# Gated linear attention: masks and level sums for two heads at a time, the second pair's sums on GpSimd

## Chip, cores, metric

The kernel runs on one core of a Trainium2 chip. The metric is the device time of one execution in microseconds (us); the median of three runs of the kernel before is 3550.8 us (3543.39 to 3557.36).

## What is computed

One step of a two-part encoder layer: normalisation and one input projection, then gated linear attention (GLA, 4 heads, keys of 64, values of 128) beside stick-breaking attention (8 heads), then an output projection and an MLP, for 2048 prompt frames and 64 sample frames. The change touches GLA alone, which in the reference is, for a chunk of 64 frames:

```python
def gla_chunk(S, inp):
    q, k, v, la = inp
    b = jnp.cumsum(la, axis=2)
    diff = b[:, :, :, None, :] - b[:, :, None, :, :]
    decay = jnp.exp(jnp.where(causal[None, None, :, :, None], diff, -jnp.inf))
    scores = jnp.einsum('bhtd,bhsd,bhtsd->bhts', q, k, decay)
    o = jnp.einsum('bhts,bhsv->bhtv', scores, v) + jnp.einsum('bhtd,bhdv->bhtv', q * jnp.exp(b), S)
    b_end = b[:, :, -1:, :]
    S_new = jnp.exp(b_end[:, :, 0, :])[..., None] * S + jnp.einsum('bhsd,bhsv->bhdv', k * jnp.exp(b_end - b), v)
    return S_new, o
```

After it the output is normalised per head and multiplied with a gate.

## The kernel before

The phases run one after another, with a barrier between them: projection, GLA, stick-breaking attention, output projection, MLP. All engines' programs and all semaphores are written out by hand.

The GLA phase (`phase_gla`) handles 17 tiles of 128 frames (two chunks each) in a software pipeline of three stages. Slot t does stage 1 of tile t, stage 2 of tile t-1 and stage 3 of tile t-2. Slots 2 to 15 are a hardware loop of two slots a turn; slots 0, 1 and 16 to 18 are written out.

- Stage 1 prepares a tile. GpSimd rounds the log decays `lat` to a high part (`lah`, L970, here "the cast") and subtracts it for the low part (`lal`, L972, "the split"). TensorE transposes queries and keys (L779) and sums the decays by matrices of ones (L785, L786). ScalarE takes exponentials (`ex`, L871). VectorE copies the transposed keys (`qkT`, L942) and multiplies: `kx` (L947), `qx` (L948), `qb` (L949) for each pair of heads, then `ke` (L954).
- Stage 2 attends. TensorE computes for a pair of heads the partial scores of six levels and the diagonal into PSUM (`psc`, L806, L809). VectorE multiplies each head's 512 columns with a mask into `sm` (L898, "the mask"). Then the level sums: for each of the levels 32, 16, 8, 4, 2, 1 the level's 64 columns are added into one half of the last 128 columns of `sm` (L911), six adds a head, each on top of the one before. TensorE multiplies the sums with the values and adds the state's part into `po`, head by head (L817 to L819, "a head"). TensorE also computes the state updates (L796), which VectorE adds into the states `st` (L891).
- Stage 3 normalises. ScalarE squares `po`, VectorE sums the squares (`ss`, L924), GpSimd computes `ms` (L976) and the inverse root `r` (L979), VectorE writes `on` (L930), GpSimd multiplies `on` with the gate into `mo` (L983), and SyncE stores it.

GpSimd's other work is `sgg` (L990), the gate times the norm's weights of tile t-1, in stage 2.

Order in a slot. VectorE: masks of pair 0 (heads 0 and 1), states, `ss`, level sums of pair 0, `on`, masks of pair 1, states, level sums of pair 1, then stage 1 of the next tile. GpSimd: cast, split, `ms`, `r`, `mo`, `sgg`. TensorE: scores of pair 0, state update, scores of pair 1, state update, stage 1, the four heads' outputs.

SyncE loads queries and keys, log decays and the gate (`qk`, `lat`, `sg`, L727) of tile t+1 in slot t, into the buffers that tile t-1 used. So it waits first for `sgg` of tile t-1:

```python
                    sp.wait_ge(s_qb, 2 * t)
                    sp.wait_ge(s_ke, t)
                    stop_at(sp, s_sgg, t, s_pass_sp)
                    h1, p1, t1 = before(h, p, -1)
                    load(h1, p1)
```

The cast of a tile waits until all three loads have landed. In slot 1, SyncE issues after these loads those for the first head of the next phase (`load_first`, tensors `hd_`).

Of the kernel before, what the change touches and what calls it, by code (L numbers as in the profile page):

```python
# [15 lines left out]
ALU = mybir.AluOpType  # L16
# [3 lines left out]
P = 128  # L20
# [14 lines left out]
CHUNK = 64  # L35
LEVELS = (32, 16, 8, 4, 2, 1)
# [48 lines left out]
def stop_at(eng, sem, value, passed):  # L85

    eng.wait_ge(sem, value)
    eng.sem_inc(passed, 1)
# [548 lines left out]
NL = len(LEVELS)  # L637
DCOLS = (NL + 1) * P
SCOLS = NL * CHUNK + P


def right(ap, level):

    return ap.rearrange("p (n a l) -> p n a l", a=2, l=LEVELS[level])[:, :, 1, :]


def phase_gla(nc, gqk, gv, sgate, la, gla_g, state_in, ident, sum_mats, end_mat, score_mask, mix, new_state, pad_values, load_first):


    with Pool(nc, "gl") as m:  # L650
# [4 lines left out]
        mask = m.sb("mask", [P, SCOLS])  # L655
# [27 lines left out]
        psc = m.ps("psc", [P, 2, 512])  # L683
# [5 lines left out]
         s_ua, s_st, s_sc, s_sm, s_lv, s_as, s_lh, s_ll, s_o, s_sq, s_ss, s_ms, s_r, s_on, s_mo) = [m.sem(n) for n in names]  # L689
        s_in, s_v, s_md = m.sems("in", 2), m.sems("v", 2), m.sems("md", 2)  # L690
        s_pass_sp, s_pass_pe, s_pass_pool = m.sem("pass_sp"), m.sem("pass_pe"), m.sem("pass_pool")
        s_am, s_vz, s_hin, s_hv = m.sem("am"), m.sem("vz"), m.sem("hin"), m.sem("hv")
        s_si, s_so, s_sp = m.sem("si"), m.sem("so"), m.sem("sp")
        block = m.block()
# [14 lines left out]
        def before(h, p, n):  # L709

            q = p - n
            h = h + q // 2
            return h, q % 2, h * 2 + q % 2
# [54 lines left out]
        @block.tensor  # L768
        def _(pe):
            pe.wait_ge(s_c, 128)  # L770
            pe.wait_ge(s_am, 2)

            def stage1(h, p):
                t = h * 2 + p
                pe.wait_ge(s_in[p], 48 * (h + 1))
                pe.wait_ge(s_trq, t)
                pe.wait_ge(s_trk, t)
                for c in range(4):
                    mm = pe.transpose(pt[:, c * P:(c + 1) * P], qk[:, p, c * P:(c + 1) * P], idt[:])  # L779
                mm.then_inc(s_tr, 1)  # L780
                pe.wait_ge(s_ll, t + 1)
                for a in range(2):
                    for i, (lo, hi) in enumerate(((0, 512), (512, DCOLS))):
                        pe.wait_ge(s_dx, 4 * t + 2 * a + i - 1 if a or i else 4 * t)
                        pe.matmul(pd[:, i, 0:hi - lo], lah[:, p, a * P:(a + 1) * P], am[:, lo:hi], start=True, stop=False)  # L785
                        pe.matmul(pd[:, i, 0:hi - lo], lal[:, p, a * P:(a + 1) * P], am[:, lo:hi],  # L786
                                  start=False, stop=True).then_inc(s_d, 1)
                pe.wait_ge(s_nx, t)
                pe.matmul(pn[:, 0:256], ae[:], lah[:, p, :], start=True, stop=False)
                pe.matmul(pn[:, 0:256], ae[:], lal[:, p, :], start=False, stop=True).then_inc(s_n, 1)  # L790

            def chunk_update(p, c):
                for hd in range(GLA_HEADS):
                    a, half = hd // 2, slice(64 * (hd % 2), 64 * (hd % 2) + 64)
                    tok = slice(CHUNK * c, CHUNK * c + CHUNK)
                    mm = pe.matmul(pu[half, a * DV:(a + 1) * DV], ke[tok, p, hd * DK:(hd + 1) * DK],  # L796
                                   v[tok, p, hd * DV:(hd + 1) * DV], start=True, stop=True)
                mm.then_inc(s_ua, 1)

            def scores(h, p, t, a):  # L800

                halves = (slice(0, 64), slice(64, 128))
                pe.wait_ge(s_sm, 4 * t + 2 * a)
                for i in range(NL):
                    for e, half in enumerate(halves):
                        pe.matmul(psc[:, e, i * CHUNK:(i + 1) * CHUNK], kx[half, p, a, i, :], right(qx[half, p, a, i, :], i),  # L806
                                  start=True, stop=True)
                for e, half in enumerate(halves):
                    pe.matmul(psc[:, e, NL * CHUNK:SCOLS], qkT[half, p, 2 + a, :], qkT[half, p, a, :],  # L809
                              start=True, stop=True).then_inc(s_sc, 1)  # L810

            def outputs(h, p, t, hd):
                a, half = hd // 2, slice(64 * (hd % 2), 64 * (hd % 2) + 64)
                dst = po[:, hd * DV:(hd + 1) * DV]
                pe.wait_ge(s_as, 4 * t + hd + 1)
                pe.wait_ge(s_o, 4 * t + hd)
                pe.matmul(dst, sm[:, hd, NL * CHUNK:SCOLS], v[:, p, hd * DV:(hd + 1) * DV], start=True, stop=False)  # L817
                pe.matmul(dst, qb[half, p, a, 0:P], st[half, p, 0, a], start=False, stop=False)
                pe.matmul(dst, qb[half, p, a, P:2 * P], st[half, p, 1, a], start=False, stop=True).then_inc(s_o, 1)  # L819

            def slot(h, p, stages, sample):
                if 2 in stages:
                    h1, p1, t = before(h, p, 1)
                    pe.wait_ge(s_kx, 2 * t + 1)
                    pe.wait_ge(s_qx, 2 * t + 1)
                    scores(h1, p1, t, 0)
                    pe.wait_ge(s_v[p1], 16 * (h1 + 1))
                    pe.wait_ge(s_ke, t + 1)
                    stop_at(pe, s_st, 4 * t, s_pass_pe)
                    chunk_update(p1, 0)  # L830
                    pe.wait_ge(s_kx, 2 * t + 2)
                    pe.wait_ge(s_qx, 2 * t + 2)
                    scores(h1, p1, t, 1)
                    stop_at(pe, s_st, 4 * t + 2, s_pass_pe)
                    chunk_update(p1, 1)
                if 1 in stages:
                    stage1(h, p)
                if 2 in stages:
                    pe.wait_ge(s_on, t)
                    pe.wait_ge(s_qb, 2 * t + 2)  # L840
                    if sample:
                        pe.wait_ge(s_si, 16)
                    for hd in range(GLA_HEADS):
                        outputs(h1, p1, t, hd)

            pipeline(pe, slot)
# [31 lines left out]
        def _(dve):  # L878
# [12 lines left out]
                    dve.scalar_tensor_tensor(out=dst, in0=src, scalar=ex[:, p, a, end:end + 1], in1=pu[:, a * DV:(a + 1) * DV],  # L891
                                             op0=ALU.mult, op1=ALU.add).then_inc(s_st, 1)

            def masked(t, hd):
                dve.wait_ge(s_sc, 4 * t + hd + 1)
                if not isinstance(t, int) or t > 0:
                    dve.wait_ge(s_o, 4 * t + hd - 3)
                dve.tensor_tensor(sm[:, hd], psc[:, hd % 2], mask[:], ALU.mult).then_inc(s_sm, 1)  # L898

            def level_sums(t, pair):  # L900

                for i in range(NL):
                    for e in range(2):
                        hd = 2 * pair + e
                        if i == 0:
                            dve.wait_ge(s_sm, 4 * t + hd + 1)
                        else:
                            dve.wait_ge(s_lv, (t * 2 + pair) * 2 * (NL - 1) + 2 * (i - 1) + e + 1)
                        whole = sm[:, hd, NL * CHUNK:SCOLS]
                        part = sm[:, hd, i * CHUNK:(i + 1) * CHUNK].rearrange("p (n l) -> p n l", l=LEVELS[i])  # L910
                        dve.tensor_tensor(right(whole, i), right(whole, i), part, ALU.add).then_inc(s_as if i == NL - 1 else s_lv, 1)  # L911

            def slot(h, p, stages, sample):
                if 2 in stages:
                    h1, p1, t = before(h, p, 1)
                    if sample:
                        dve.wait_ge(s_si, 16)
                    masked(t, 0)
                    masked(t, 1)
                    new_states(h1, p1, t, 0, sample)  # L920
                if 3 in stages:
                    h2, p2, t2 = before(h, p, 2)
# [7 lines left out]
                    dve.tensor_tensor(on[:].rearrange("p (h d) -> p h d", d=DV), po[:].rearrange("p (h d) -> p h d", d=DV),  # L930
                                      r4[:].unsqueeze(2).to_broadcast([P, GLA_HEADS, DV]), ALU.mult).then_inc(s_on, 1)
                if 2 in stages:
                    masked(t, 2)
                    masked(t, 3)
                    dve.wait_ge(s_st, 4 * t + 2)
                    new_states(h1, p1, t, 1, sample)
                    level_sums(t, 1)
                if 1 in stages:
                    t = h * 2 + p
                    dve.wait_ge(s_tr, t + 1)  # L940
# [18 lines left out]
        def _(pool):  # L959
# [4 lines left out]
            def slot(h, p, stages, sample):  # L964
# [8 lines left out]
                if 3 in stages:  # L973
                    h2, p2, t2 = before(h, p, 2)
                    stop_at(pool, s_ss, t2 + 1, s_pass_pool)
                    pool.tensor_scalar(ms4[:], ss4[:], 1.0 / DV, EPS, ALU.mult, ALU.add).then_inc(s_ms, 1)  # L976
                    pool.wait_ge(s_ms, t2 + 1)
                    pool.wait_ge(s_on, t2)
                    pool.tensor_tensor(r4[:], ms4[:], half_pow[:], ALU.pow).then_inc(s_r, 1)  # L979
                if 3 in stages:  # L980
                    pool.wait_ge(s_on, t2 + 1)
                    pool.wait_ge(s_md[p2], 16 * h2)
                    pool.tensor_tensor(mo[:, p2], on[:], sgg[:, p2], ALU.mult).then_inc(s_mo, 1)  # L983
# [860 lines left out]
```

## Time and profile before

| | us |
|---|---|
| median of three runs | 3550.8 |
| lowest, highest | 3543.39, 3557.36 |
| profiled execution, its span | 3553.5 |
| GLA loop, stretch looked at | 757 to 1005 |

The profiled execution's own time is its span, from the first to the last instruction. The page gives busy time, share of the span and the costliest groups of instructions. The views used here are the table of busy time by stretch, the list of a line's instructions, and the timeline, which merges equal instructions that follow one another. Durations of neighbouring VectorE instructions overlap by some 0.07 us, so their costs are read from start to start. "Idle before" is how long the engine did nothing ahead of the instruction, and behind the arrow stands what ended it.

### The profile page before, as it was taken

The page shows a single profiled execution, that of the slowest core. Times are in us where ns is not written, and L with a number is a line of the kernel's source. Part 1 is how long each engine was busy: PE and PEld are TensorE (multiplying, and loading weights), DVE is VectorE, ACT ScalarE, POOL GpSimd, SP SyncE. Part 2 cuts the span into 40 slices and gives each one's busy share as a digit, 9 for nine tenths or more (in the row PEclk, how much of TensorE's full clock was granted, in tenths as well). Part 3 has the DMA queues.
Part 4 walks back from the last instruction along what each step waited for, and adds up shares of the span by engine and source line. Part 5 has one row for each costly group of instructions (what it writes and reads, how often), then busy time and mean ns, then how long its engine had stood idle before and what let it go on. Part 6 is the DMA issues. An engine that isn't in the chain of part 4 may idle for free. (4 is left out here: it accounts for less than half of the span.)

```text
span 3553.5 us, 48415 instructions
## 1 busy us (share of the span) xinstructions
PE 3228.6 (91%) x17416; PEld 2740.7 (77%) x17416; DVE 2017.8 (57%) x2853; ACT 1362.9 (38%) x1711; POOL 581.0 (16%) x379
## 2 busy tenths in 40 slices
PE   6999999979977787877779969999999999999999
PEld 5878777867767676777768758888888888899898
DVE  3545453459979899999933334444444444444444
ACT  3332423112248787788822222222222222222221
POOL 2131313013340000000000022222222222211210
PEclk8999999978869899899989989999999999999999
DMA  4535353342242211122035673335323523242221
GB/s 156 185 132 184 119 177 115 107 128 80 80 114 55 56 37 44 32 55 55 7 108 189 189 258 101 96 95 190 102 97 95 195 94 94 95 143 76 83 83 39
DMA packets 283612, 385.83 MB, mean 109 GB/s; under 512 B 50049, under 2 KB 195730, under 8 KB 280402
## 3 DMA queue, kind: packets, MB, share of 16 engines
q1 hardware_dynamic: 283474, 384.03, 34.6%
q8 instruction: 81, 1.33, 0.2%
q14 instruction: 57, 0.47, 0.0%
HBM read 295.26 MB, written 88.74 MB: 108 GB/s over the span
## 5 line engine op out<-in xcount | busy, mean ns | idle before, releaser
L1710 POOL TENSOR_TENSOR ml_ul<-ml_ur,ml_uh 128x2048 fp32r<-128x2048 f32 x63 | 293.4, 4657 | 1136.0 <-ACT ml_uh L1658 1136.0
L1752 DVE TENSOR_TENSOR ml_ya<-ml_ya,ml_pd 128x1024 f32<-128x1024 f32 x272 | 331.6, 1220 | 259.2 <-PE ml_pd L1630 259.2
L1740 DVE TENSOR_TENSOR ml_r<-ml_r 128x512 f32<-128x512 f32 (+1 forms) x128 | 84.9, 705 | 495.6 <-ACT ml_th L1688 495.6
L1267 DVE TENSOR_TENSOR_SCAN sb_g<-sb_z,sb_g,sb_a 128x639 f32<-128x639 f32 (+7 forms) x200 | 342.4, 1712 | 4.9
L1630 PE MATMUL ml_pd<-ml_dh,ml_th 128*128 128x512 f32 x1088 | 336.4, 390 | 1.6 <-DVE ml_ya L1752 1.6
L1630 PE MATMUL ml_pd<-ml_dl,ml_th 128*128 128x512 f32 x1088 | 335.5, 390 | 0.0
L1630 PE MATMUL ml_pd<-ml_dh,ml_tl 128*128 128x512 f32 x1088 | 335.1, 389 | 0.0
L1156 PE MATMUL sb_z<-hd_kt,hd_qh 128*128 128x512 f32 (+3 forms) x360 | 157.0, 436 | 163.1 <-DVE sb_g L1267 87.4
L1665 ACT ACTIVATE ml_dh<-ml_dr 128x2048 fp32r<-128x2048 f32 x64 | 122.8, 1919 | 473.8 <-PE ml_pd L1630 469.8
L1185 PE MATMUL sb_po<-hd_v,sb_wt 128*128 128x64 f32 x2256 | 303.8, 287 | 0.0
L1185 PEld LDWEIGHTS sb_po<-hd_v,sb_wt 128*128 128x128 f32 x2256 | 293.4, 206 | 3.5
L1682 ACT ACTIVATE ml_r<-ml_pu 128x512 f32<-128x512 f32 (+1 forms) x128 | 78.2, 611 | 536.4 <-PE ml_pu L1616 536.4
L1616 PE MATMUL ml_pu<-ml_xh,ml_uh 128*128 128x512 f32 (+1 forms) x1280 | 264.8, 353 | 21.0 <-DMA ml_xh<-h_t_hi 20.4
L1616 PE MATMUL ml_pu<-ml_xl,ml_uh 128*128 128x512 f32 (+1 forms) x1280 | 264.9, 353 | 1.6 <-DMA ml_xl<-h_t_lo 1.6
L1616 PE MATMUL ml_pu<-ml_xh,ml_ul 128*128 128x512 f32 (+1 forms) x1280 | 263.3, 352 | 0.0
L1616 PEld LDWEIGHTS ml_pu<-ml_xh,ml_uh 128*128 128x128 f32 x1280 | 215.8, 189 | 53.2 <-DMA ml_xh<-h_t_hi 20.8
L1616 PEld LDWEIGHTS ml_pu<-ml_xl,ml_uh 128*128 128x128 f32 x1280 | 215.2, 189 | 32.5 <-DMA ml_xl<-h_t_lo 2.4
L1616 PEld LDWEIGHTS ml_pu<-ml_xh,ml_ul 128*128 128x128 f32 x1280 | 214.5, 188 | 30.1
L1630 PEld LDWEIGHTS ml_pd<-ml_dh,ml_tl 128*128 128x128 f32 x1088 | 204.3, 188 | 43.0
L1630 PEld LDWEIGHTS ml_pd<-ml_dl,ml_th 128*128 128x128 f32 x1088 | 204.2, 188 | 42.8
L1630 PEld LDWEIGHTS ml_pd<-ml_dh,ml_th 128*128 128x128 f32 x1088 | 201.9, 188 | 45.5 <-DVE ml_ya L1752 5.8
L1156 PEld LDWEIGHTS sb_z<-hd_kt,hd_qh 128*128 128x128 f32 x360 | 75.0, 208 | 209.6 <-DVE sb_g L1267 110.7
(168 smaller groups left out, 5702.6 us busy)
## 6 DMA issues: line engine op xcount, KB each, us to landing
ml_ur<-in_w_up SPq DMA_DIRECT2D x64, 1024.0 KB
ml_dr<-in_w_down SPq DMA_DIRECT2D x64, 1024.0 KB, 4.9
pj_wr<-in_w_in SPq DMA_DIRECT2D x48, 1024.0 KB, 5.5
k_t<-pj_stT SPq DMA_DIRECT2D x21, 512.0 KB, 3.2
hd_kt<-k_t SPq DMA_DIRECT2D x8, 1344.0 KB, 9.3
pj_xb<-in_x SPq DMA_DIRECT2D x17, 512.0 KB, 6.6
q_t<-pj_stT SPq DMA_DIRECT2D x17, 512.0 KB, 3.2
hd_qh<-q_t SPq DMA_DIRECT2D x16, 544.0 KB, 12.3
```

What stands on the lines that cost most here:

```text
L1156: pe.matmul(dst, qh[:, p, t * P:(t + 1) * P], keys, start=True, stop=False)
L1185: mm = pe.matmul(po[:, tt % 2, 0:HD], wt[:, place(gi, 4, NGR), c * P:(c + 1) * P], v[:, p, key], start=(first and j == 0 and c == 0), stop ...
L1267: ins = dve.tensor_tensor_scan(g[:, u % 2, n - 2::-1], z[:, u % 2, n - 1:0:-1], a[:, place(u, 3), n - 2::-1], g[:, u % 2, n - 1:n], ALU.ad ...
L1616: mm = pe.matmul(pu[:, f, bank, 0:size], w[:, p, c, f * P:(f + 1) * P], xx[:, b % 2, c, at:at + size], start=(i == 0 and c == 0), stop=(i ...
L1630: mm = pe.matmul(pd[:, q, n * 512:(n + 1) * 512], tt[:, p, f, j * P:(j + 1) * P], w[:, p, f, n * 512:(n + 1) * 512], start=(i == 0 and f = ...
L1665: act.activation(dh[:, p], dr[:], ACT.Copy).then_inc(s_dh, 1)
L1682: act.activation(dst, src, ACT.Relu).then_inc(s_r, 1)
L1710: pool.tensor_tensor(ul[:, p], ur[:], raw(uh[:, p]), ALU.subtract).then_inc(s_ul, 1)
L1740: dve.tensor_tensor(r[:, f, 0:n], r[:, f, 0:n], r[:, f, 0:n], ALU.mult).then_inc(s_sq, 1)
L1752: dve.tensor_tensor(ya[:, j], ya[:, j], pd[:, q], ALU.add).then_inc(s_ya, 1)
```

## The change

The mask of a pair becomes one VectorE instruction for both heads (1024 columns), which waits for both heads' scores. The level sums of a pair become six adds of 2 x 64 columns, where there were twelve of 64. Pair 0's stay on VectorE, in the same place. Pair 1's go to GpSimd, between `r` and `mo`, where the first of them waits for pair 1's mask. Outputs of heads 2 and 3 wait for GpSimd's last add through a semaphore of their own. The buffers stay as they are, and no DMA instruction changes.

```diff
@@ outputs (TensorE)
-                pe.wait_ge(s_as, 4 * t + hd + 1)
+                pe.wait_ge((s_as, s_as2)[hd // 2], t + 1)
@@ VectorE
-            def masked(t, hd):
-                dve.wait_ge(s_sc, 4 * t + hd + 1)
+            def masked(t, pair):
+                dve.wait_ge(s_sc, 4 * t + 2 * pair + 2)
                 if not isinstance(t, int) or t > 0:
-                    dve.wait_ge(s_o, 4 * t + hd - 3)
-                dve.tensor_tensor(sm[:, hd], psc[:, hd % 2], mask[:], ALU.mult).then_inc(s_sm, 1)
+                    dve.wait_ge(s_o, 4 * t + 2 * pair - 2)
+                dve.tensor_tensor(sm[:, 2 * pair:2 * pair + 2], psc[:], mask[:].unsqueeze(1).to_broadcast([P, 2, SCOLS]),
+                                  ALU.mult).then_inc(s_sm, 1)
...
                 for i in range(NL):
-                    for e in range(2):
-                        hd = 2 * pair + e
-                        if i == 0:
-                            dve.wait_ge(s_sm, 4 * t + hd + 1)
-                        else:
-                            dve.wait_ge(s_lv, (t * 2 + pair) * 2 * (NL - 1) + 2 * (i - 1) + e + 1)
-                        whole = sm[:, hd, NL * CHUNK:SCOLS]
-                        part = sm[:, hd, i * CHUNK:(i + 1) * CHUNK].rearrange("p (n l) -> p n l", l=LEVELS[i])
-                        dve.tensor_tensor(right(whole, i), right(whole, i), part, ALU.add).then_inc(s_as if i == NL - 1 else s_lv, 1)
+                    if i == 0:
+                        dve.wait_ge(s_sm, 2 * t + pair + 1)
+                    else:
+                        dve.wait_ge(s_lv, t * (NL - 1) + i)
+                    both = sm[:, 2 * pair:2 * pair + 2]
+                    whole = both[:, :, NL * CHUNK:SCOLS].rearrange("p e (n a l) -> p e n a l", a=2, l=LEVELS[i])[:, :, :, 1, :]
+                    part = both[:, :, i * CHUNK:(i + 1) * CHUNK].rearrange("p e (n l) -> p e n l", l=LEVELS[i])
+                    dve.tensor_tensor(whole, whole, part, ALU.add).then_inc(s_as if i == NL - 1 else s_lv, 1)
...
                 if 2 in stages:
-                    masked(t, 2)
-                    masked(t, 3)
+                    masked(t, 1)
                     dve.wait_ge(s_st, 4 * t + 2)
                     new_states(h1, p1, t, 1, sample)
-                    level_sums(t, 1)
@@ GpSimd, between r and mo
+                if 2 in stages:
+                    _, _, t = before(h, p, 1)
+                    for i in range(NL):
+                        if i == 0:
+                            stop_at(pool, s_sm, 2 * t + 2, s_pass_pool)
+                        else:
+                            pool.wait_ge(s_lv2, t * (NL - 1) + i)
+                        both = sm[:, 2:4]
+                        whole = both[:, :, NL * CHUNK:SCOLS].rearrange("p e (n a l) -> p e n a l", a=2, l=LEVELS[i])[:, :, :, 1, :]
+                        part = both[:, :, i * CHUNK:(i + 1) * CHUNK].rearrange("p e (n l) -> p e n l", l=LEVELS[i])
+                        pool.tensor_tensor(whole, whole, part, ALU.add).then_inc(s_as2 if i == NL - 1 else s_lv2, 1)
```

What stands in a row on GpSimd in one slot of the loop, before (line, operation, result and sources, shape; `gl_` is the phase):

```order
L970 CAST gl_lah<-gl_lat 128x256
L971 REGISTER_ALU
L972 TENSOR_TENSOR gl_lal<-gl_lat,gl_lah 128x256
L87 ISA
L976 TENSOR_SCALAR gl_ms<-gl_ss 128x4
L979 TENSOR_TENSOR gl_r<-gl_ms,gl_half_pow 128x4
L982 REGISTER_ALU
L983 TENSOR_TENSOR gl_mo<-gl_on,gl_sgg 128x512
L987 REGISTER_ALU
L990 TENSOR_TENSOR gl_sgg<-gl_sg,gl_gb 128x512
```

And the piece of that slot after, from `r` to `sgg`, where the L87 row is the wait for the mask:

```order
L977 TENSOR_TENSOR gl_r<-gl_ms,gl_half_pow 128x4
L87 ISA
L988 TENSOR_TENSOR gl_sm<-gl_sm 128x2x2x32
L984 ISA
L988 TENSOR_TENSOR gl_sm<-gl_sm 128x2x4x16
L984 REGISTER_ALU
L988 TENSOR_TENSOR gl_sm<-gl_sm 128x2x8x8
...
L988 TENSOR_TENSOR gl_sm<-gl_sm 128x2x64
L991 REGISTER_ALU
L992 TENSOR_TENSOR gl_mo<-gl_on,gl_sgg 128x512
L996 REGISTER_ALU
L999 TENSOR_TENSOR gl_sgg<-gl_sg,gl_gb 128x512
```

Six adds now stand between `r` and `mo`, and `sgg` behind them.

VectorE in the same slot before, from the last add of pair 1 into stage 1:

```order
L911 TENSOR_TENSOR gl_sm<-gl_sm 128x64
L940 ISA
L942 COPY gl_qkT<-gl_pt 128x256
L945 ISA
L947 TENSOR_TENSOR gl_kx<-gl_ex,gl_qkT 128x768
L948 TENSOR_TENSOR gl_qx<-gl_ex,gl_qkT 128x768
L949 TENSOR_TENSOR gl_qb<-gl_ex,gl_qkT 128x2x64
```

And after, from `on` into stage 1:

```order
L930 TENSOR_TENSOR gl_on<-gl_po,gl_r 128x512
L896 REGISTER_ALU
L899 TENSOR_TENSOR gl_sm<-gl_psc,gl_mask 128x1024
L887 REGISTER_ALU
L892 SCALAR_TENSOR_TENSOR gl_st<-gl_st,gl_ex,gl_pu 128x128
L892 SCALAR_TENSOR_TENSOR gl_st<-gl_st,gl_ex,gl_pu 128x128
L938 ISA
L940 COPY gl_qkT<-gl_pt 128x256
L943 ISA
L945 TENSOR_TENSOR gl_kx<-gl_ex,gl_qkT 128x768
L946 TENSOR_TENSOR gl_qx<-gl_ex,gl_qkT 128x768
L947 TENSOR_TENSOR gl_qb<-gl_ex,gl_qkT 128x2x64
```

The copy and the multiplies of stage 1 now follow the state update directly, and run while GpSimd adds.

## Rows read from the trace of the kernel before

**Rows 1.** The page: its head.
```profile
span 3553.5 us, 48415 instructions
```

**Rows 2.** Busy time by stretch: length, PE, PEld, DVE, ACT, POOL; clock, DMA.
```profile
757.00:1005.00 248.00, 225.80 (x1814) 181.52 (x1814) 228.39 (x703) 53.69 (x112) 87.87 (x94) 0.83 0.31 90
999.00:1009.00 10.00, 7.52 (x24) 5.53 (x24) 4.59 (x17) 0.60 (x1) 2.74 (x4) 0.50 0.08 29
```

**Rows 3.** One line's instructions, 776 to 983 us: ns min/median/max, first and last start.
```profile
L930 DVE TENSOR_TENSOR gl_on<-gl_po,gl_r x15: 690/692/694, 776.3 to 982.4; 128x512 f32<-128x512 f32 x15
```

**Rows 4.** Timeline of VectorE, one slot: start, us, engine, line, operation, count.
```profile
869.93 0.42 DVE L942 COPY gl_qkT<-gl_pt 128x256 f32<-128x256 f32 x1
870.50 0.96 DVE L947 TENSOR_TENSOR gl_kx<-gl_ex,gl_qkT 128x768 f32<-128x768 f32 x1
...
872.24 0.28 DVE L949 TENSOR_TENSOR gl_qb<-gl_ex,gl_qkT 128x128 f32<-128x128 f32 x1
...
873.31 1.15 DVE L948 TENSOR_TENSOR gl_qx<-gl_ex,gl_qkT 128x768 f32<-128x768 f32 x1
874.38 0.81 DVE L949 TENSOR_TENSOR gl_qb<-gl_ex,gl_qkT 128x128 f32<-128x128 f32 x1
...
877.16 0.67 DVE L924 TENSOR_REDUCE gl_ss<-gl_o 128x4 f32<-128x512 f32 x1
877.76 1.71 DVE L911 TENSOR_TENSOR gl_sm<-gl_sm 128x64 f32<-128x64 f32 x12
879.42 0.69 DVE L930 TENSOR_TENSOR gl_on<-gl_po,gl_r 128x512 f32<-128x512 f32 x1
880.02 1.28 DVE L898 TENSOR_TENSOR gl_sm<-gl_psc,gl_mask 128x512 f32<-128x512 f32 x2
...
881.73 2.54 DVE L911 TENSOR_TENSOR gl_sm<-gl_sm 128x64 f32<-128x64 f32 x12
```

**Rows 5.** Timeline of GpSimd: tile 2's cast, then the same slot; idle before in brackets.
```profile
760.18 0.40 POOL L970 CAST gl_lah<-gl_lat 128x256 fp32r<-128x256 f32 x1 [9.61 <-DMA gl_sg<-gate]
...
873.73 1.31 POOL L972 TENSOR_TENSOR gl_lal<-gl_lat,gl_lah 128x256 fp32r<-128x256 f32 x1
878.03 0.26 POOL L976 TENSOR_SCALAR gl_ms<-gl_ss 128x4 f32<-128x4 f32 x1 [2.99 <-DVE gl_ss L924]
878.38 1.01 POOL L979 TENSOR_TENSOR gl_r<-gl_ms,gl_half_pow 128x4 f32<-128x4 f32 x1
880.19 1.28 POOL L983 TENSOR_TENSOR gl_mo<-gl_on,gl_sgg 128x512 f32<-128x512 f32 x1 [0.80 <-DVE gl_on L930]
881.42 1.28 POOL L990 TENSOR_TENSOR gl_sgg<-gl_sg,gl_gb 128x512 f32<-128x512 f32 x1
887.49 0.43 POOL L970 CAST gl_lah<-gl_lat 128x256 fp32r<-128x256 f32 x1 [4.79 <-DMA gl_sg<-gate]
```

**Rows 6.** One line's instructions in the MLP: ns min/median/max, first and last start.
```profile
L1752 DVE TENSOR_TENSOR ml_ya<-ml_ya,ml_pd x272: 1206/1222/1222, 2102.9 to 3548.2; 128x1024 f32<-128x1024 f32 x136
```

**Rows 7.** The same view of GpSimd's cast and split, all tiles.
```profile
L970 POOL CAST gl_lah<-gl_lat x17: 396/483/1234, 746.6 to 976.2; 128x256 fp32r<-128x256 f32 x17
L972 POOL TENSOR_TENSOR gl_lal<-gl_lat,gl_lah x17: 723/987/1320, 747.1 to 976.8; 128x256 fp32r<-128x256 f32 x17
```

**Rows 8.** Timeline of TensorE: scores, two heads' outputs, two heads late in the phase.
```profile
876.87 1.56 PE L806 MATMUL gl_psc<-gl_qx,gl_kx 64*128 64x64 f32 x24 [0.59 <-DVE gl_sm L898]
...
885.94 0.46 PE L817 MATMUL gl_po<-gl_v,gl_sm 128*128 128x128 f32 x2
...
887.19 0.46 PE L817 MATMUL gl_po<-gl_v,gl_sm 128*128 128x128 f32 x2
...
1000.92 0.77 PE L817 MATMUL gl_po<-gl_v,gl_sm 128*128 128x128 f32 x2
...
1002.99 0.77 PE L817 MATMUL gl_po<-gl_v,gl_sm 128*128 128x128 f32 x2 [0.15 <-DVE gl_sm L911]
```

**Rows 9.** Timeline of SyncE's DMA queue: one issue of the next phase's first loads.
```profile
760.49 17.36 SPq L1025 DMA_DIRECT2D hd_v<-in_cache_v  x1
```

More of the change, by code:

```diff
@@ L691, in phase_gla @@
         s_pass_sp, s_pass_pe, s_pass_pool = m.sem("pass_sp"), m.sem("pass_pe"), m.sem("pass_pool")
+        s_lv2, s_as2 = m.sem("lv2"), m.sem("as2")
         s_am, s_vz, s_hin, s_hv = m.sem("am"), m.sem("vz"), m.sem("hin"), m.sem("hv")
@@ L802, in scores @@
                 halves = (slice(0, 64), slice(64, 128))
-                pe.wait_ge(s_sm, 4 * t + 2 * a)
+                pe.wait_ge(s_sm, 2 * t + a)
                 for i in range(NL):
@@ L918, in slot @@
                     masked(t, 0)
-                    masked(t, 1)
                     new_states(h1, p1, t, 0, sample)
```

## The prediction

> **What bounds the kernel now.** The profiled run spans 3553.5 us [rows 1]. Phases follow one another behind barriers, so a change to the GLA phase can win or lose only the length of that phase, and what it takes longer the end comes later. So I read the table by stretch first: over the GLA loop (757 to 1005 us) VectorE is busy for 228.4 of 248 us, TensorE for 225.8 at a mean granted clock of 0.83, GpSimd for 87.9 [rows 2]. VectorE is full, and TensorE only 1% behind it. A slot's length is the distance between two writes of `on`: 15 of them lie between 776.3 and 982.4 us, 206.1 / 14 = 14.72 us [rows 3].
>
> Then the timelines of one slot. VectorE runs without a gap [rows 4]. GpSimd idles 4.79 us before the cast of the next tile and 2.99 us before `ms` [rows 5]. The first is no free time: `sgg` ends at 882.70, SyncE then loads the next tile, and the cast starts when `sg` has landed, at 887.49. So **sgg to cast is 4.79 us of transfer**, and only the 2.99 us ahead of `ms` are slack.
>
> **What the change removes on VectorE.** Pair 1's level sums go: 2.54 us from 881.73. Pair 0's took 1.71, so 0.83 of it is time lost beside GpSimd's `sgg` [rows 4, 5]. Two masks of 512 become one of 1024; a VectorE op on PSUM of that size takes 1.22 us in the MLP [rows 6], against 1.28 for two [rows 4]. Pair 0's twelve adds of 64 elements (1.66 us from start to `on`) become six of 128, each depending on the one before. One takes 0.28 (the `qb` row, 128 elements), and a dependent start comes 0.15 us after its source ended (`qkT` 869.93 + 0.42, `kx` at 870.50) [rows 4]: without that gap 6 x 0.28 = 1.7, with it 6 x 0.43 = 2.6 us. So this half costs 0 to 0.9 us; I take 0.5. Net on VectorE: about -2 us a slot, before what GpSimd's adds cost it.
>
> **What it adds on GpSimd.** No row shows an add of 128 elements there. A subtract of 256 takes 0.72 us at its least and a multiply of 512 1.28 [rows 5, 7]: 2.2 ns an element and 0.16 fixed, so 0.44 us. Bounds are 0.26 (the tiny `ms` op) and 0.72; I take 0.44, being a line through its two nearest neighbours. The dependent gap on GpSimd is 0.09 (`ms` ends 878.29, `r` starts 878.38) [rows 5]. Six steps of about 0.52 make 3.0 us.
>
> **Where they stand.** In program order they are behind `r` and ahead of `mo` and `sgg`. The first waits for pair 1's mask. `mo` waited for `on` alone before. Queued behind the wait are `mo`, `sgg` and, behind `sgg`, SyncE's loads for the next tile; behind those the cast and split of that tile on GpSimd, and behind these, on the same engine, `ms` and `r`, for which VectorE's `on` waits, and pair 1's mask stands behind `on`. That is a ring, once round per slot:
> - `r` done to pair 1's mask done: 0.03 + `on` 0.60 + mask 1.22 = 1.85 us [rows 4 to 6].
> - mask to first add: 0.2, as from `ss` (ends 877.83) to `ms` (878.03) [rows 4, 5].
> - six adds: 3.0 us alone.
> - `mo` and `sgg`: 880.19 to 882.70, 2.51 us [rows 5].
> - `sgg` to cast: 4.79 us.
> - cast and split: 0.40 + 0.08 + 0.72 = 1.20 us alone [rows 7].
> - `ms` and `r`: 878.03 to 879.39, 1.36 us [rows 5].
>
> Alone that is 14.9 us, already 0.2 over today's step. The old ring lacked the mask (1.2), the hop and the adds, and had the 3 us of slack.
>
> **Contention makes it longer.** VectorE's ops with two SBUF inputs and GpSimd's exclude each other: the split at 873.73 came 0.42 us into a `qx` and took 1.31 us [rows 4, 5] instead of 0.72 [rows 7], and the `qb` that came next, at 874.38, took 0.81 instead of 0.28 [rows 4]. An op with a PSUM input does not lose: the masks ran at their pace under `mo` [rows 4, 5]. They take turns, and GpSimd's turn costs VectorE 0.53 us for the split's 256 elements, so 0.28 for 128. After the mask VectorE has the state update and the copy of `qkT`, 1.0 us without two SBUF inputs, then `kx`, `qx`, `qb` twice and `ke`, 4.2 us with. The first two adds fit into the free 1.0 us. Adds 3 to 6 each meet a `kx` or `qx` that has just begun and wait for the rest of its 0.87 us: 0.61, 0.59, 0.79 and 0.59 when I lay them out one after another, 2.6 us in all. With about 0.1 each for `mo`/`sgg` (they meet `qb` and `ke`) and the split, the ring is **14.9 + 2.6 + 0.2 = 17.7 us**; I take 17.6. VectorE itself is blocked by four adds (1.1 us) and `mo` (1.1 us), so of its 2 us nothing is left even where it is not waiting.
>
> The rows show the block ending when the reads do: the adds of pair 0 took 1.71 us with the 1.01 us long `r` (4 elements) beside them [rows 4, 5]. The Trainium skill (SBUF — State Buffer, Who interferes with whom) says that the loser is blocked for the whole instruction; the `r` row disagrees, and by the rule the four adds would hold VectorE 0.16 us longer each, which gives a ring of about 18.1 us and 3603 us by that estimate. The Trainium skill (Perfetto Trace Analysis, Optimizing Scalar/DVE Operations) also doubts that moving work between these two engines helps.
>
> **TensorE** has room in that ring. Heads 2 and 3 of the outputs follow the adds (1.25 us each, 885.94 to 887.19), then scores (1.6 us and some 0.3 for the last product), mask 0, scores again, and pair 1's scores are ready some 3.5 us before the ring asks for the mask. At the lower clock a head takes 2.07 us (1000.92 to 1002.99) [rows 8]; with scores longer in the same ratio, that is +1.6 + 1.2 + 1.2, about that room.
>
> **Sum.** 14 slots, 3 to 16, have a load ahead of them: 14 x (17.6 - 14.72) = 40 us. Start: the loads of tile 2 now come behind slot 1's adds, and the first attention head's loads stand behind them on SyncE's queue. Those held SyncE for 17.36 us in one issue [rows 9]. Tile 2 was cast at 760.18 [rows 5] and now about 771; `on` comes first at 776.3, so that costs nothing. But the head loads shift by some 11 us, to about 790, and tile 3's loads come behind them: about +5 us once. End: +0.3. Total **+45 us**. That is 3598.5 for the profiled run; its span is 2.7 us above the median of the runs, and on the median, 3550.8, it makes **3596 us** (+1.3%).
>
> **Rivals.**
> - *No contention*: the adds slip through while VectorE waits. Ring 14.9: 14 x 0.2 + 5 + 0.3 = +8 us, 3559. Against it stand the rows above: VectorE starts `kx` as soon as the copy is done. Chance 0.17; this is "same".
> - *Clock*: the new wait in front of heads 2 and 3 leaves TensorE idle for some 3 us a slot, and the lower of its two clock levels (1.2 instead of 2.4 GHz) holds throughout, as in 999 to 1009, where it had waited before [rows 2]. Then TensorE's own round sets the pace: hop and adds 5.7, heads 4.1, scores 3.1, mask 1.2, scores 3.1, mask 1.2 = 18.4 us. 14 x 0.8 more than my forecast: 3607. Against it: with waits of 0.6 us in each slot (the one before the scores at 876.87 [rows 8]) the mean is 0.83, so much would have to change. Chance 0.13.
> - *Faster*: the ring does not bind, VectorE loses its 2 us and TensorE is the bound at 225.8 / 248 x 14.72 = 13.4 us. 15 x -1.3 = -20: 3531. It decides if the ring falls under 13.4 us, 1.5 below its sum without a lost turn: adds at the price of `ms` (0.26, four elements) take off 1.1, and the transfer would have to be 0.4 shorter too. Chance 0.05.
> - My forecast: 0.65.
>
> The range holds 8 in 10: from 3558, which takes in most of the no-contention case, to 3614, which takes in adds of 0.6 us and the low clock. About 0.5% (18 us) is what can be told from no change. Forecast and clock rival together give slower 0.78; no contention, and a fifth of the faster rival that falls short of 18 us, same 0.18; the rest of it, faster 0.04.
>
> **What would show it.** Right: `on` to `on` about 17.6 us; VectorE busy well under 90% of the loop; GpSimd's adds, the first two near 0.44 us and the later ones about 1; `ms` starting straight after the split, without its 3 us; `sgg` some 9 us after `on` instead of 2.6. Wrong: `ms` still waiting for `ss`, adds all of one length, or TensorE's scores arriving late at the mask.

## The result, and the profile after

The changed kernel takes 3608.95 us (median; 3604.05 to 3613.29), the kernel before, run beside it on the same chip, 3554.08 (3543.39 to 3560.31). The ratio is 1.0148, with a 95% interval of 1.0127 to 1.0168: 55 us slower, where 45 were forecast. The range of 3558 to 3614 holds it.

The page's head and the busy time of the loop's stretch (columns as in [rows 2]), after:

```profile
span 3608.8 us, 47973 instructions
```

```profile
757.00:1005.00 248.00, 215.01 (x1484) 174.21 (x1482) 185.14 (x299) 46.13 (x97) 132.38 (x163) 0.71 0.27 78
```

Beside [rows 1, 2]: the span is 55.3 us longer, VectorE's busy share fell from 92% to 75%, GpSimd's rose from 35% to 53%, and TensorE's granted clock fell from 0.83 to 0.71. No engine is full any more: what sets the pace is not one engine but something that goes round.

Where the time went is seen at two places: `on`, 15 times as in [rows 3], and TensorE's first instruction of the next phase, of before and then of after (timeline: start, us, engine, line, operation).

```profile
L930 DVE TENSOR_TENSOR gl_on<-gl_po,gl_r x15: 683/692/692, 775.0 to 1031.4; 128x512 f32<-128x512 f32 x15
```

```profile
1018.38 0.47 PE L1156 MATMUL sb_z<-hd_kt,hd_qh 128*128 128x128 f32 x1 [11.40 <-ACT sb_dmr L1207]
```

```profile
1070.39 0.48 PE L1165 MATMUL sb_z<-hd_kt,hd_qh 128*128 128x128 f32 x1 [11.37 <-ACT sb_dmr L1216]
```

From the first `on` to the fifteenth it is 256.4 us, where it was 206.1: +50.3. The next phase begins 52.0 us later. So 52 of the 55 us lie in the GLA phase, and nearly all of those between these 15 instructions. Below, the start of that TensorE instruction serves as **the end of the GLA phase**.

The waits in the loop (776 to 1000 us; us in total, times, longest), before:

```profile
POOL gl_ms L976 <- DVE gl_ss L924: 54.9, 15, 11.0
...
DVE gl_sm L898 <- PE gl_psc L809: 8.2, 7, 2.0
```

and after:

```profile
DVE gl_sm L899 <- PE gl_psc L810: 31.5, 11, 5.6
...
POOL gl_sm L988 <- DVE gl_sm L899: 28.0, 13, 2.4
...
PE gl_po L818 <- POOL gl_sm L988: 14.0, 7, 3.0
...
DVE gl_on L930 <- POOL gl_r L977: 9.5, 7, 3.2
...
POOL gl_ms L974 <- DVE gl_ss L924: 1.1, 2, 0.7
```

GpSimd's slack ahead of `ms`, 54.9 us in 15 waits, is down to 1.1 in two. In its place there are new waits: for the mask on GpSimd, for GpSimd's adds on TensorE in about every second slot, and for `r` on VectorE in about every second slot. There the ring of the prediction closes. In the other slots VectorE comes to `on` last, and its mask of pair 0 has waited for TensorE's scores: a second round, through TensorE. The ring can be read off GpSimd's timeline (idle before in brackets), one slot and the beginning of the next:

```profile
902.90 0.40 POOL L968 CAST gl_lah<-gl_lat 128x256 fp32r<-128x256 f32 x1 [5.63 <-issue]
903.37 0.73 POOL L970 TENSOR_TENSOR gl_lal<-gl_lat,gl_lah 128x256 fp32r<-128x256 f32 x1
904.19 0.19 POOL L974 TENSOR_SCALAR gl_ms<-gl_ss 128x4 f32<-128x4 f32 x1
904.46 1.01 POOL L977 TENSOR_TENSOR gl_r<-gl_ms,gl_half_pow 128x4 f32<-128x4 f32 x1
907.51 5.71 POOL L988 TENSOR_TENSOR gl_sm<-gl_sm 128x128 f32<-128x128 f32 x6 [2.04 <-DVE gl_sm L899]
913.19 1.31 POOL L992 TENSOR_TENSOR gl_mo<-gl_on,gl_sgg 128x512 f32<-128x512 f32 x1
914.46 1.44 POOL L999 TENSOR_TENSOR gl_sgg<-gl_sg,gl_gb 128x512 f32<-128x512 f32 x1
920.93 0.40 POOL L968 CAST gl_lah<-gl_lat 128x256 fp32r<-128x256 f32 x1 [5.03 <-DMA gl_sg<-gate]
...
926.52 3.82 POOL L988 TENSOR_TENSOR gl_sm<-gl_sm 128x128 f32<-128x128 f32 x6 [2.35 <-DVE gl_sm L899]
```

`ms` at 904.19 starts 0.09 us after the split, where [rows 5] had 2.99 us of idle time. The adds take 5.71 us in this slot and 3.82 in the next. `sgg` ends at 915.90, 9.7 us after `on` ended (906.20 below), and the cast follows 5.03 us later. VectorE, from the same slot:

```profile
900.79 1.91 DVE L912 TENSOR_TENSOR gl_sm<-gl_sm 128x128 f32<-128x128 f32 x6
...
905.51 0.69 DVE L930 TENSOR_TENSOR gl_on<-gl_po,gl_r 128x512 f32<-128x512 f32 x1 [2.81 <-POOL gl_r L977]
...
908.31 1.01 DVE L945 TENSOR_TENSOR gl_kx<-gl_ex,gl_qkT 128x768 f32<-128x768 f32 x1
...
920.34 1.23 DVE L899 TENSOR_TENSOR gl_sm<-gl_psc,gl_mask 128x1024 f32<-128x1024 f32 x1 [5.56 <-PE gl_psc L810]
...
924.42 0.68 DVE L930 TENSOR_TENSOR gl_on<-gl_po,gl_r 128x512 f32<-128x512 f32 x1
```

VectorE does pair 0's six adds in 1.91 us, waits 2.81 for `r`, then starts `kx` at 908.31, while GpSimd is in its second add, and later waits 5.56 us for scores. TensorE in the same slot:

```profile
909.16 0.46 PE L818 MATMUL gl_po<-gl_v,gl_sm 128*128 128x128 f32 x2
...
913.28 0.80 PE L818 MATMUL gl_po<-gl_v,gl_sm 128*128 128x128 f32 x2 [3.02 <-POOL gl_sm L988]
...
916.87 2.17 PE L807 MATMUL gl_psc<-gl_qx,gl_kx 64*128 64x64 f32 x18
...
921.71 2.82 PE L807 MATMUL gl_psc<-gl_qx,gl_kx 64*128 64x64 f32 x24 [0.45 <-DVE gl_sm L899]
```

```profile
913.30:922.00 8.70, 8.19 (x52) 6.85 (x52) 3.14 (x6) 0.60 (x1) 3.59 (x4) 0.50 0.43 136
```

Head 1's product takes 0.46 us. Then TensorE waits 3.02 us for GpSimd's last add, and head 2's takes 0.80: the clock granted from there to 922 is 0.50, the lower level. The scores that follow are late and slow. Pair 0's are at work from 916 to past 919 (the row at 916.87 holds 18 of their 24), and for these the mask waited 5.56 us; pair 1's take 2.82, against 1.56 in [rows 8]. So this slot takes 18.9 us (905.51 to 924.42). From the second `on` to the fifteenth the 13 slots take 16.8 to 18.9, 17.90 on the mean (232.7 / 13).

### The profile page after: what moved, and what is told of

Read it like the earlier page. It is cut to its first block and busy times, and to the rows that moved or that the text cites. A ratio compares the mean times of both kernels' runs of the same rounds, so it can differ in the third digit from the quotient of the medians.

```text
span 3608.8 us, 47973 instructions
## 1 busy us (share of the span) xinstructions
PE 3264.6 (90%) x17416; PEld 2772.0 (77%) x17416; DVE 2008.2 (56%) x2513; ACT 1363.3 (38%) x1711; POOL 649.0 (18%) x481
```

## The experiments

Each was run beside the kernel before, whose median is given with it. The end of the phase is 1018.4 us before and 1070.4 with the change. Ends of the phase, and slots, are those of one profiled execution each, and are good to some us only: the kernel before with PSUM operands, below, takes the time of the kernel before, and its phase ends 5.6 us later.

**Take the loads out of the ring.** `sgg` moves ahead of `ms` on GpSimd, and on SyncE the store of `mo`, which waits for GpSimd, moves behind the loads.

```diff
@@ GpSimd
...
+                    pool.tensor_tensor(sgg[:, p1], sg[:, p1], gb[:].rearrange("p h d -> p (h d)"), ALU.mult).then_inc(s_sgg, 1)
...
                     stop_at(pool, s_ss, t2 + 1, s_pass_pool)
...
-                    pool.tensor_tensor(sgg[:, p1], sg[:, p1], gb[:].rearrange("p h d -> p (h d)"), ALU.mult).then_inc(s_sgg, 1)
@@ SyncE
-                    sp.wait_ge(s_mo, t2 + 1)
-                    sp.dma_start(mix[bass.ds(t2 * P, P), 0:512], mo[:, p2]).then_inc(s_md[p2], 16)
...
                     load(h1, p1)
+                    sp.wait_ge(s_mo, t2 + 1)
+                    sp.dma_start(mix[bass.ds(t2 * P, P), 0:512], mo[:, p2]).then_inc(s_md[p2], 16)
```

> The changed kernel with sgg moved ahead of ms on GpSimd, and SyncE's loads of the next tile ahead of the store of mo, so that the loads no longer stand behind the adds; the adds stay on GpSimd. Theory A (the ring through GpSimd's queue and the loads sets the slot): on to on falls from 17.9 us to what TensorE's own round takes, about 16 to 17, and the 23.7 us of the first step to about 16; some 20 to 35 us faster than the changed kernel, 3575 to 3590. Theory B (the loss is TensorE waiting for GpSimd's slow adds): no change, 3609.

3589.65 us against 3557.4: ratio 1.0084 (1.0066 to 1.0101); the phase ends at 1053.1. GpSimd in one slot:

```profile
921.12 0.59 POOL L968 CAST gl_lah<-gl_lat 128x256 fp32r<-128x256 f32 x1
...
922.46 1.27 POOL L977 TENSOR_TENSOR gl_sgg<-gl_sg,gl_gb 128x512 f32<-128x512 f32 x1
927.92 0.19 POOL L981 TENSOR_SCALAR gl_ms<-gl_ss 128x4 f32<-128x4 f32 x1 [4.19 <-DVE gl_ss L924]
```

The cast no longer waits for a load, and `ms` waits 4.19 us for `ss` again: the ring through the transfer is gone, and 17 of the 52 us with it. What is left, 16.9 us a slot (236.4 / 14), is not GpSimd's queue; the waits that are left point at the round through TensorE, in which the adds still stand (10.6 us for the adds ahead of head 2, 25.9 for scores ahead of the mask).

**Take the contention out.** `kx` and `qx` read the transposed keys and queries from PSUM instead of their copy in SBUF, so each has one SBUF input; the queries' scale factor moves into the masks.

```diff
-    dve.tensor_tensor(kx[:, p, a], decays, qkT[:, p, 2 + a:3 + a].to_broadcast([P, NL, P]), ALU.mult).then_inc(s_kx, 1)
+    dve.tensor_tensor(kx[:, p, a], pt[:, (2 + a) * P:(3 + a) * P].unsqueeze(1).to_broadcast([P, NL, P]), decays, ALU.mult).then_inc(s_kx, 1)
...
-    masks.append((j // (2 * half) == rights // (2 * half)) & ((j // half) % 2 == 0))
+    masks.append(((j // (2 * half) == rights // (2 * half)) & ((j // half) % 2 == 0)) * DK ** -0.5)
```

> The changed kernel, where kx and qx take the transposed keys and queries from PSUM instead of their SBUF copy (the query scale goes into the mask), so that VectorE's long multiplies have one SBUF input and do not exclude GpSimd. Theory A: GpSimd's six adds take 3.1 us in every slot instead of 3.8 to 5.7, the ring falls by about 2 us to 15.8, total 3575 to 3585, still slower than before. Theory C (the loss is contention alone): back to 3554. No contention at all: adds and total unchanged.

3569.2 us against 3557.4: ratio 1.0042 (1.0021 to 1.0063); the phase ends at 1035.9. All adds on GpSimd, with the least, median and longest in ns, after the change and then with the PSUM operand:

```profile
L988 POOL TENSOR_TENSOR gl_sm<-gl_sm x102: 452/462/1289, 760.0 to 1054.0; 128x128 f32<-128x128 f32 x102
```

```profile
L988 POOL TENSOR_TENSOR gl_sm<-gl_sm x102: 452/457/472, 761.0 to 1019.5; 128x128 f32<-128x128 f32 x102
```

No add is longer than 0.472 us now, and six take 3.15 in every slot. It takes back 34 of the 52 us, more than expected. What the expectation left out is seen in the same trace: with short adds TensorE hardly waits for them either (0.9 us in one wait, where there were 14.0 in seven), and its granted clock is 0.79 in the loop instead of 0.71. The same test shows whom an add waits for. The Trainium skill (SBUF — State Buffer, Who interferes with whom) says that a VectorE instruction with two SBUF inputs contends with a GpSimd instruction that reads SBUF, and one with a single SBUF input does not. These two rows agree.

**Both at once.**

> Both edits of the two runs above. Theory A: neither the loads nor contention are left in the way, TensorE's 13.4 to 14 us set the slot, 3538 to 3552, at or under the kernel before. Theory B: the adds on GpSimd (3.1 us) still hold TensorE, 3575 or more.

3561.47 us against 3557.4: ratio 1.0007 (0.9993 to 1.0021); the phase ends at 1029.4. With the loads out of the ring and the contention gone, the loss can no longer be told from nothing (at most 0.2%, 7 us). So these two together hold the loss, net of what the edit frees on VectorE. But the expectation was missed: this is the time of the kernel before, not less. Busy time of 13 slots, from the second `on` to the fifteenth (before, then both edits):

```profile
790.38:982.45 192.07, 174.81 (x1428) 140.61 (x1428) 182.32 (x548) 43.50 (x91) 74.20 (x78) 0.85 0.25 80
```

```profile
792.09:993.59 201.50, 185.28 (x1431) 149.50 (x1431) 157.78 (x288) 43.20 (x91) 98.39 (x156) 0.80 0.23 73
```

VectorE is busy for 12.1 us a slot instead of 14.0 (157.78 / 13 and 182.32 / 13), and the slots are no shorter: 15.5 us on the mean (217.1 / 14). TensorE, busy for 185 of 201.5 us at 0.80 instead of 0.85, is the fullest engine. The miss was to take VectorE's freed time for a gain. Why the clock is lower no run shows.

**Pairs on VectorE, nothing on GpSimd.** The masks and level sums per pair stay; pair 1's six adds go back to VectorE.

> The changed kernel without GpSimd's part: masks and level sums for two heads at a time, both pairs on VectorE, in the order of the kernel before. Theory A: the same as the kernel before within 10 us, since VectorE's six dependent adds take 1.9 us against 1.7 for twelve and the two masks 0.1 less. Theory D (the wider, dependent VectorE ops cost the time): 3590 or more.

3563.82 us against 3557.4: ratio 1.002 (1.0008 to 1.0032); the phase ends at 1030.7. As expected, so the grouping alone explains at most a quarter of the loss. What it costs lies in eight slots of 15.7 to 18.0 us between six of 14.5 and 14.6 (before, four slots of 14 took 15.6 to 15.8, the others 14.0 to 14.4). One of them (VectorE's mask, TensorE's scores there, and those of the slot after; then the busy time of 13 slots):

```profile
818.46 1.22 DVE L899 TENSOR_TENSOR gl_sm<-gl_psc,gl_mask 128x1024 f32<-128x1024 f32 x1 [3.22 <-PE gl_psc L810]
819.83 2.82 PE L807 MATMUL gl_psc<-gl_qx,gl_kx 64*128 64x64 f32 x24 [0.45 <-DVE gl_sm L899]
...
835.88 1.56 PE L807 MATMUL gl_psc<-gl_qx,gl_kx 64*128 64x64 f32 x24 [0.91 <-DVE gl_sm L899]
```

```profile
790.01:993.08 203.07, 185.72 (x1422) 150.23 (x1420) 184.13 (x366) 43.40 (x91) 74.82 (x78) 0.79 0.24 76
```

The scores take 2.82 us at the lower level and 1.56 at the higher.

**The queue alone.** As the last, and GpSimd does six adds of the same size, behind the same wait and in the same place, on a buffer that nobody reads. So the ring through GpSimd is there, but TensorE does not wait for the adds.

```diff
+                        both = dm2[:]
...
+                        pool.tensor_tensor(whole, whole, part, ALU.add).then_inc(s_lv3, 1)
```

> Both pairs' level sums on VectorE, and GpSimd does six adds of the same shape and with the same wait for the mask, at the same place in its program, but on a tile of zeros that nobody reads; TensorE does not wait for them. Theory A: the ring is whole, on to on about 17 to 18 us, total 3600 to 3620. Theory B (TensorE's wait for GpSimd's adds costs the time): as without GpSimd's part, about 3555 to 3565.

3583.6 us against 3556.08: ratio 1.0074 (1.0047 to 1.0102); the phase ends at 1050.8. It falls between the theories. GpSimd, then one `qx` of VectorE and the busy time of 13 slots:

```profile
912.06 0.40 POOL L971 CAST gl_lah<-gl_lat 128x256 fp32r<-128x256 f32 x1 [5.29 <-DMA gl_sg<-gate]
...
913.35 0.19 POOL L977 TENSOR_SCALAR gl_ms<-gl_ss 128x4 f32<-128x4 f32 x1
...
916.95 3.13 POOL L991 TENSOR_TENSOR gl_dm<-gl_dm 128x128 f32<-128x128 f32 x6 [2.32 <-DVE gl_sm L900]
```

```profile
905.57 2.02 DVE L948 TENSOR_TENSOR gl_qx<-gl_ex,gl_qkT 128x768 f32<-128x768 f32 x1
```

```profile
797.70:1014.50 216.80, 198.21 (x1425) 160.23 (x1424) 201.79 (x365) 43.15 (x90) 107.88 (x156) 0.74 0.23 71
```

Slots take 16.7 us (216.8 / 13), and in this one `ms` follows the split without idle time; elsewhere it waits up to 1.1 us. But `on` waits for `r` in two slots only, 3.1 us in all, 2.8 of them in the first. VectorE is busy for 15.5 us a slot, 1.4 more than in the last run (201.79 / 13 and 184.13 / 13): `mo` and `sgg` now come later and lie on `kx` and `qx`, which take up to 2.02 us where `kx`, of the same size, took 0.96 in [rows 4]. So the run does not tell what the delay in GpSimd's queue costs from what VectorE loses beside the delayed `mo` and `sgg`. The six adds themselves never last longer than 0.472 us: beside them VectorE does short adds, not `kx` and `qx`. By the ends of the phase, the 52 us can be laid out as 12 for the grouping, 20 for the wait and the adds in GpSimd's program, with what they do to VectorE (1050.8 - 1030.7), and 20 for adds that are longer and that TensorE waits for (1070.4 - 1050.8). By the ratios the same three are about 7, 19 and 26 us.

**Was VectorE the bound before?** The kernel before, with the PSUM operands alone.

> The kernel before, with kx and qx reading the transposed keys and queries from PSUM (the query scale in the mask). VectorE sets the slot there and loses some 0.7 us a slot beside cast and split; half to all of it should come back: 3540 to 3552. If TensorE sets the slot as much as VectorE, no change.

3554.56 us against 3556.08: ratio 0.9987 (0.997 to 1.0005), no change that can be told. Busy time of 13 slots, and a wait in the loop (776 to 1000 us):

```profile
789.84:987.94 198.10, 183.49 (x1433) 148.16 (x1431) 178.07 (x547) 43.74 (x91) 63.81 (x78) 0.80 0.25 78
```

```profile
DVE gl_sm L898 <- PE gl_psc L809: 17.7, 12, 3.8
```

VectorE is busy for 13.7 us a slot instead of 14.0 (178.07 / 13). That is 0.3 us, not the 0.7 expected, 4 us in 14 slots, and the interval (11 us faster to 2 slower) can't exclude it. The trace says more: TensorE's granted clock is 0.80 instead of 0.85, it is the busier engine, and the mask now waits 17.7 us for its scores, where it waited 8.2. So in this execution VectorE was not the only bound. That time taken off it buys nothing is shown by the run with both edits, where it was 1.9 us a slot.

**The wait alone.** The kernel before; GpSimd waits for pair 1's mask ahead of `mo`, without adds.

```diff
                 if 3 in stages:
+                    if 2 in stages:
+                        _, _, tm = before(h, p, 1)
+                        stop_at(pool, s_sm, 4 * tm + 4, s_pass_pool)
                     pool.wait_ge(s_on, t2 + 1)
```

> The kernel before, where GpSimd waits for pair 1's mask ahead of mo, without any add. Theory A: this lengthens the ring by 1.4 us, which the 3.1 us of slack ahead of ms take up: same time, the idle ahead of ms down to about 1.7 us. If that idle is no slack: 14 x 1.4 = 20 us slower.

3570.41 us against 3556.08: ratio 1.0032 (1.0011 to 1.0053); the phase ends at 1032.3. VectorE's adds of pair 1, and GpSimd:

```profile
873.12 3.78 DVE L911 TENSOR_TENSOR gl_sm<-gl_sm 128x64 f32<-128x64 f32 x12
```

```profile
872.95 1.28 POOL L986 TENSOR_TENSOR gl_mo<-gl_on,gl_sgg 128x512 f32<-128x512 f32 x1 [2.18 <-DVE gl_sm L898]
874.18 1.28 POOL L993 TENSOR_TENSOR gl_sgg<-gl_sg,gl_gb 128x512 f32<-128x512 f32 x1
...
884.42 0.26 POOL L976 TENSOR_SCALAR gl_ms<-gl_ss 128x4 f32<-128x4 f32 x1 [1.92 <-DVE gl_ss L924]
```

`ms` keeps 1.92 us of slack here, and no less in any other slot, so this ring does not bind, as the first theory said. The same time that it forecast did not come: the phase is 14 us longer, by a way that neither theory had. `mo` and `sgg` now both lie on pair 1's adds, which take 3.78 us, where 2.54 was read from [rows 4]. That is 1.2 us a slot on VectorE, and the slots are 1.0 us longer (15.7).

**Is it the clock?** The changed kernel, with six matmuls of no use between heads 1 and 2, where TensorE waits for the adds.

```diff
                     for hd in range(GLA_HEADS):
+                        if hd == 2:
+                            pe.wait_ge(s_o, 4 * t + hd)
+                            for _ in range(6):
+                                pe.matmul(po[:, 2 * DV:3 * DV], qb[0:64, p1, 1, 0:P], st[0:64, p1, 0, 1], start=True, stop=True)
                         outputs(h1, p1, t, hd)
```

> The changed kernel with six matmuls more on TensorE in every slot, between heads 1 and 2 of the outputs, where it waits for GpSimd's adds (3.0 us in one slot, none in the next); they write where head 2 is about to write anyway, and change no result. Six cost about 6 x 0.33 = 2.0 us at the higher clock level. Theory A, that the idle time ahead of head 2 is what the lower clock level follows, and that this makes every second slot 18.9 us instead of 16.8: granted clock of the loop back from 0.71 to about 0.8, scores ahead of pair 0's mask in time, slots all at about 17.0 to 17.6, the kernel 5 to 15 us faster than the changed one, 3594 to 3604. Theory B, that the clock falls for another reason: the granted clock stays at 0.71, the six matmuls are only more work, and the kernel takes as long as the changed one or up to 14 x 1 us more, 3607 to 3623.

3604.94 us against 3546.37: ratio 1.0158 (1.0134 to 1.0183), which is the changed kernel's own. Busy time of the loop, of the changed kernel and then with the six matmuls, and these matmuls and head 2 on TensorE:

```profile
776.00:1000.00 224.00, 193.68 (x1330) 156.90 (x1330) 167.24 (x270) 41.83 (x89) 120.49 (x148) 0.71 0.26 76
```

```profile
776.00:1000.00 224.00, 207.06 (x1533) 169.68 (x1532) 169.59 (x282) 42.41 (x90) 116.08 (x153) 0.78 0.25 75
```

```profile
912.21 1.60 PE L848 MATMUL gl_po<-gl_st,gl_qb 64*128 64x128 f32 x12
913.74 0.49 PE L818 MATMUL gl_po<-gl_v,gl_sm 128*128 128x128 f32 x2
```

On the clock the first theory holds in most slots: head 2's product takes 0.49 us here, where it took 0.80, the granted clock of the loop rises from 0.71 to 0.78, and nine of the last 13 slots take 17.2 to 17.4 us. In two slots, of 18.9 us, TensorE still waits 1.2 and 1.3 us for the adds, and head 2 runs at the lower level. On the time the theory does not hold: the mean is 17.6 us (229.0 / 13), 0.3 less a slot. So the unequal slots go with the wait and the clock. What the clock costs by itself the run does not show, since the six matmuls take 1.6 us of TensorE's round, and the mask of pair 0 waits for scores as before (38.2 us in 13 waits).

## Why the prediction was right

Direction and most of the size came out as worked out: GpSimd's slack is gone, VectorE is far from full, and a slot takes 17.9 us where 17.6 were forecast. The runs support it from three sides: without the transfers in the ring 17 us come back, without the contention 34, without GpSimd's part 40. These overlap and are not to be added. Of VectorE's 2 us almost nothing was left, as forecast: it is busy for 13.7 us a slot (177.49 / 13, from 798.71 to 1031.43), and was for 14.0.

The mechanism came out in part. `on` waited for `r` in seven of the 13 slots within 776 to 1000 us, in three of them for 0.28 us; in the others VectorE came last, behind scores up to 5.6 us late. With the loads out of the ring a slot still took 16.9 us. The step that this shows wrong is that TensorE "has room in that ring": the round through TensorE and GpSimd's adds is only about 1 us a slot shorter than the ring. The prediction knew the condition (at the lower clock level the room is used up) and gave it a chance of 0.13. That the sum came within 0.3 us of the slot is in part luck: terms too large and too small made up for one another. The terms:

| Term | forecast, us | mean of slots 2 to 15 |
|---|---|---|
| `r` to the mask's end | 1.85 | 1.99 |
| mask to first add | 0.2 | 0.18 |
| six adds | 5.6 | 4.93 |
| `mo` and `sgg`, with lost turns | 2.6 | 2.94 |
| `sgg` to cast | 4.79 | 5.59 (one slot 10.7, the others about 5.2) |
| cast and split, with lost turns | 1.3 | 1.24 |
| hop, `ms` and `r` | 1.36 | 1.47 |
| sum | 17.7 | 18.3 (17.9 without the slot of 10.7) |

Each measured term begins where the one before ends, so the sum is the slot by construction; what little idle time the ring has is in its first and last rows.

- **VectorE's part.** Pair 0's six adds take 1.91 us alone (up to 2.6 where the cast and the split lie beside them) where twelve took 1.71 [rows 4]: +0.2, inside the 0 to 0.9 given.
- **The adds.** An add alone takes 0.46 us (0.44 forecast). In 7 of 14 slots, as in the one shown, six take 5.7 us, with four of them held up to 1.05, 1.05, 1.26 and 1.05 us, as laid out in advance. In the other seven VectorE comes to `kx` later and the adds take 3.8 to 5.1, 4.1 on the mean. The forecast of 5.6 in every slot was too much by 0.7 us, because it took every slot to be alike.
- **The lost turns of `mo` and `sgg`** were taken too small (0.1): one of the two took 1.44 or 1.98 us instead of 1.28. The transfer took 0.4 us more than before. These made up for the adds.
- **The clock rival** (chance 0.13) is true in part. In four of the last 13 slots TensorE waits 1.2 to 3.0 us for the adds, head 2 runs at the lower level (0.80 us for its product instead of 0.46), the scores come 5.6 us late, and the slot takes 18.9 us. In two more, of 17.8 and 18.5 us, it waits 1.4 and 2.3 us and head 2 still runs at the higher level. The rival was priced as a case of its own, at 18.4 us in all slots. In fact ring and clock take turns: behind each of these six slots the adds take 3.8 to 4.3 us and TensorE does not wait for them. The prediction had listed late scores as a sign against itself; they are there (31.5 us in 11 waits) beside the ring. With the wait filled the slot is 17.6, the very number forecast, but with other work in it, so this bears out nothing.
- **The faster rival and "VectorE is full".** The step named VectorE as the bound, with TensorE 1% behind it. The run with both edits shows that this was read too narrowly: 1.9 us a slot less on VectorE gave nothing. So the 2 us a slot that the change takes off VectorE would not have been worth 2 us even if they had been left to it. The faster rival, which took TensorE's 13.4 us a slot as a floor, asked for a time that no run reached: in the three runs with PSUM operands TensorE's granted clock was 0.79 or 0.80 instead of 0.85. The shortest slot with all three stages, of any run, took 14.0 us.
- **No contention** (chance 0.17): excluded by the adds of up to 1.289 us. The run with PSUM operands is this case: it lost 15 us where 8 were given, at 15.6 us a slot (203.3 / 13) where 14.9 were summed.
- **Start and end.** The prediction gave 5 us to the head loads that come behind tile 2's. GpSimd's casts of tiles 2 and 3, and SyncE's issue between them, after:

```profile
770.62 0.40 POOL L968 CAST gl_lah<-gl_lat 128x256 fp32r<-128x256 f32 x1 [5.51 <-DMA gl_sg<-gate]
...
796.08 0.40 POOL L968 CAST gl_lah<-gl_lat 128x256 fp32r<-128x256 f32 x1 [10.69 <-issue]
```

```profile
771.31 17.07 SPq L1034 DMA_DIRECT2D hd_v<-in_cache_v  x1
```

Tile 2's cast came at 770.62 (771 forecast), the long issue moved from 760.49 [rows 9] to 771.31, and tile 3's cast then waited 10.69 us. The first step from `on` to `on` takes 23.7 us, 5.8 above the later mean. At the other end +0.3 was given; from the fifteenth `on` to the seventeenth it takes 3.1 us more than before; those slots have the adds in TensorE's round as well, but no run takes this apart. So the 52 us are 14 x 3.18 = 44.5 for the slots (40 forecast), 5.8 for the first step (5), 3.1 at the end (0.3), less 1.3 for a first `on` that comes earlier.
- **What stays open.** The last 3 us of the 55 lie behind the GLA phase, in work that the change doesn't touch. From the end of the phase to the end of the program it is 2535.1 us before and 2538.4 after, and 2528.9 to 2545.4 in all ten profiled executions here, so 3 us are within what executions differ by. How the middle 20 us divide between the ring and VectorE's lost time is open. How much TensorE's wait for the adds costs by itself, in the changed kernel with everything else as it is, wasn't tried: taking that wait away makes a race.

## What to carry to other kernels

Work that is moved to an engine with idle time also brings its wait there; follow what is queued behind it, up to the DMA loads and back to the engine that was to be relieved, and sum that ring before counting what was saved. In a loop where two engines are busy within a few per cent of each other, work taken off one of them alone may be worth nothing (here 1.9 us a slot off VectorE, in the run with both edits). If VectorE and GpSimd must work side by side, give VectorE's long instructions an operand in PSUM: here that took GpSimd's adds from 1.29 us at the most to 0.47.

## What was not expected of the hardware

- The two engines take turns instruction by instruction, so a chain of short adds loses far more than one long instruction: six adds of 0.46 us took 5.71 beside `kx` and `qx`, while `mo` of 1.28 took 1.31 to 1.98. The Trainium skill (SBUF — State Buffer, Who interferes with whom) says that issue order decides who is blocked, not the shape. The trace agrees in who was blocked: in the wait-alone run, where `mo` began at 872.95 and the first of VectorE's twelve short adds at 873.12, it was these that lost, 2.1 us (3.78 against the 1.71 of pair 0 in [rows 4]), and `mo` and `sgg` kept their 1.28. How much was lost went with the chain of short instructions on both sides.
- After TensorE had waited 3 us for the adds, its instructions ran at the lower clock level for the rest of the slot (granted clock 0.50; 0.80 for head 2 at 913.28, 2.82 for the scores at 921.71). It is no fixed sequel: after waits of 1.4 and 2.3 us in two other slots head 2 ran at the higher level. With the wait filled by useless matmuls head 2 ran at the higher level (0.49) in all but two of the loop's slots, and the kernel was no faster for it.
